# Expert weights loaded in 8 KB pieces, and TensorE in units of two slots, in a decoder block on one core

## The chip, the cores and the metric

The kernel runs on one core of a Trainium2 chip. The metric is the device time in microseconds of one execution; the number given for a kernel is the median of its runs. One execution was also recorded by the hardware profiler, and every row below is from that one.

## The reference

A decoder block on 256 tokens of width 2048 in float32: two attention branches, merged by gates, then a mixture of 32 experts. The change touches the experts alone:

```python
hn = rms_norm(x, g_moe[l]).reshape(t_tok, d)
...
for e in range(N_EXPERTS):
    y_e = (jax.nn.silu(hn @ w_up_gate[l, e]) * (hn @ w_up[l, e])) @ w_down[l, e]
    acc = acc + combine[:, e:e + 1] * y_e.astype(f32)
x = x + acc.reshape(b, s, d).astype(x.dtype)
return rms_norm(x, g_final)
```

`w_up_gate` and `w_up` hold 2048 rows of 512 numbers (2 KB a row) for each expert, `w_down` 512 rows of 2048 numbers (8 KB a row). That is 12 MB for an expert and 384 MB for all (1 MB is 1,048,576 bytes wherever loads are counted here; rates in GB/s are decimal). `combine` is zero but for two experts of each token.

## The kernel before

All weights pass through slots of 2 MB: four in the tile `ring`, and from the experts on four more, two in memory that is called `qkv` and two in `gates`. SyncE (its queue is SP in the rows) fills a slot by two DMAs of 1 MB (`fill`, line 328). Ahead of each slot it waits until the semaphore `slots_used` says that TensorE has done with what lay in it. So SyncE works its list in order, and TensorE in the same order; up to eight slots (16 MB) can be filled or on their way. The first eight expert slots are loaded while the dense part still runs; 368 MB are left to stream.

The experts go in eight turns of four (`SIDE`). For each expert of a turn up to 32 tokens are gathered, so that the four experts fill the 128 columns of TensorE side by side (`tile_position`). A turn is the function `experts(m)` on each engine, and takes 24 slots:

- Sixteen slots for the up stage. Slot k holds 128 rows of `w_up_gate` and of `w_up`, each for four experts; a DMA is one matrix, 128 partitions by 4 experts by 512 numbers, in pieces of one row (2 KB). Partition p holds row 128k + p. TensorE waits for each half (`wait_half`), does four matmuls with it (line 734), and frees the slot after eight.
- Between them `gather(q)` (line 712) multiplies the normed tokens by the 0/1 matrix `pick`, VectorE multiplies the result by `g_moe` and writes it as `xgT` (line 1184).
- The act step: ScalarE's silu (L887), VectorE's product (L1189), four transposes (L740) and a copy (L889).
- Eight slots for the down stage, two for each block of 512 columns of the result (line 751). After each block ScalarE or VectorE copies it out of PSUM (L893, L1193), `combine_block` (line 701) spreads it back over the tokens, VectorE adds it to `x_cols` (L1196) and ScalarE sums its squares (L898).

The next turn's `gather(0)` waits for all eight additions of the turn and for the new `pick` (L1175, `picks_made`). After the last turn come the final norm (L1218) and eight stores. Ahead of the first turn ScalarE writes the normed tokens in four blocks (L880), and TensorE waits in `gather` for the blocks that it reads (`normed_made`).

Of the kernel before, what the change touches and what calls it, by code (L numbers as in the profile page):

```python
# [30 lines left out]
P = 128  # L31
# [16 lines left out]
def decoder_block(nc, x, positions, g_mix, w_in, w_gate, lambda_params, g_subln, w_br_diff,  # L48
# [19 lines left out]
    PAIR = 2  # L68
    GROUPS = NE // SIDE
# [13 lines left out]
    with ctx:  # L83
# [29 lines left out]
        normed = part(qkv_flat, 0, TT, D)  # L113
        x2T = part(qkv_flat, 0, KD, T)
# [65 lines left out]
        g_moe_sb = sb("g_moe_sb", [P, KD])  # L180
        w_route = sb("w_route", [P, KD, NG + NE])
# [119 lines left out]
        up_d = [w[0].rearrange("(g e) (k p) n -> k g p e n", e=SIDE, p=P) for w in (w_up_gate, w_up)]  # L301
        down_d = w_down[0].rearrange("(g e) (f u p) (b n) -> b f u g p e n", e=SIDE, u=2, p=P, n=BLK)
# [15 lines left out]
        def _(sp):  # L318
# [16 lines left out]
            def expert_quarters(n, g, ahead=0):  # L335


                if n < KD:
                    return [w[n, ahead:][g] for w in up_d]
                n -= KD  # L340
                return [down_d[n // 2, n % 2, u, ahead:][g] for u in range(2)]
# [45 lines left out]
        def _(pool):  # L387
# [32 lines left out]
            with nc.allow_non_contiguous_dma("small vectors"):  # L420
                pool.dma_start(g_moe_sb[:], vec(g_moe)).then_inc(route_in, 16)
                pool.dma_start(w_route[:, :, 0:NG], w_group[0].rearrange("(k p) n -> p k n", p=P)).then_inc(route_in, 16)
                pool.dma_start(w_route[:, :, NG:], w_router[0].rearrange("(k p) n -> p k n", p=P)).then_inc(route_in, 16)
                pool.dma_start(b_route[:, 0:NG], b_group[0].partition_broadcast(P)).then_inc(route_in, 16)
                pool.dma_start(b_route[:, NG:], b_router[0].partition_broadcast(P)).then_inc(route_in, 16)
# [67 lines left out]
        def _(pe):  # L493
# [151 lines left out]
            for n in range(OUT_BLOCKS):  # L645
# [3 lines left out]
                for half in range(2):  # L649
                    m = 2 * n + half  # L650
                    if n == 0 and half == 0:
                        pe.wait_ge(mixed, 2 * OUT_BLOCKS - 1)
                        pe.wait_ge(mixT_made, OUT_BLOCKS)
                    wait_dense(m % RING, TURN_OUT + m // RING)
                    for k in range(KH):
                        for t in range(TT):
                            mm = pe.matmul(bank[pair + t][:], mixT[:, KH * half + k, t * P:(t + 1) * P],  # L657
                                           slot(m % RING)[:, k], start=(half == 0 and k == 0),
                                           stop=(half == 1 and k == KH - 1))
                    mm.then_inc(slots_used, 1)  # L660

                    if n == 0 and half == 0:
                        turn_mixed(OUT_BLOCKS - 1)
                        pe.wait_ge(mixT_made, 2 * OUT_BLOCKS)
                    if n and half == 0:
                        turn_x2(n - 1)
                    if n == 1 and half == 0:
                        pe.wait_ge(route_in, 16 * 5)
                    if 0 < n < OUT_BLOCKS - 1 and half == 1:
                        route_block(n - 1)  # L670
# [14 lines left out]
            def experts(m):  # L685

                def wait_half(n, q):
                    s = (n + RING) % MOE_RING
                    turns = m * MOE_TURNS + (n // MOE_RING + 1 + (TURN_MOE if s < RING else 0))
                    pe.wait_ge(slot_full[s][q], turns * 16)  # L690
                    return slot(s)[:, 4 * q:4 * q + 4]
# [12 lines left out]
                def gather(q):  # L704

                    if q % 2 == 0:
                        pe.wait_ge(normed_made, TT * (q // 2 + 1))
                    if q >= 2:
                        pe.wait_ge(xg_made, m * KH + q - 1)
                    for k in range(2):  # L710
                        for t in range(TT):
                            mm = pe.matmul(bank[2 + q % 2][:, k * P:(k + 1) * P],  # L712
                                           normed[:, t, (2 * q + k) * P:(2 * q + k + 1) * P],
# [4 lines left out]
                pe.wait_ge(added, m * 2 * TT * 2 + 1)  # L718
                gather(0)
                for k in range(KD):  # L720
                    if k % 2 and k < KD - 1:
                        gather(k // 2 + 1)
                    if k == 12:
# [4 lines left out]
                    if k % 2 == 0:  # L728
                        pe.wait_ge(xg_made, m * KH + k // 2 + 1)
                    for w in (1, 0):  # L730
                        weights = wait_half(k, w)
                        for j in range(SIDE):
                            c = slice(j * SLOTS, (j + 1) * SLOTS)
                            mm = pe.matmul(bank[w][c, :], xgT[:, k, c], weights[:, j],  # L734
                                           start=(k == 0), stop=(k == KD - 1),
                                           tile_position=(0, j * SLOTS))
                    mm.then_inc(slots_used, 1)
                pe.wait_ge(act_made, m + 1)
                for f in range(FF // P):
                    mm = pe.transpose(bank[4][:, f * P:(f + 1) * P], act_sb[:, 1, f * P:(f + 1) * P], ident[:])  # L740
# [3 lines left out]
                for n in range(2 * OUT_BLOCKS):  # L744
                    b = n // 2
                    for u in (1, 0):
                        weights = wait_half(KD + n, u)
                        f = 2 * (n % 2) + u
                        for j in range(SIDE):
                            c = slice(j * SLOTS, (j + 1) * SLOTS)  # L750
                            mm = pe.matmul(bank[4 + b][c, :], actT[:, f, c], weights[:, j],  # L751
                                           start=(f == 1), stop=(f == FF // P - 2),
                                           tile_position=(0, j * SLOTS))
                    mm.then_inc(slots_used, 1)
                    if b and n % 2 == 0:
                        combine_block(b - 1)
                combine_block(OUT_BLOCKS - 1)
# [12 lines left out]
        def _(act):  # L770
# [79 lines left out]
            act.wait_ge(route_in, 16 * 5)  # L850
# [18 lines left out]
            for b in range(OUT_BLOCKS):  # L869
# [9 lines left out]
                for t in range(TT):  # L879
                    act.activation(normed[:, t, b * BLK:(b + 1) * BLK], x_cols[:, t, b], ACT.Copy,  # L880
                                   scale=rstd[:, t:t + 1]).then_inc(normed_made, 1)

            def experts(m):
# [5 lines left out]
                act.activation(actT.rearrange("p a b -> p (a b)"), bank[4][:], ACT.Copy).then_inc(actT_made, 1)  # L889
                for b in range(OUT_BLOCKS):  # L890
                    if b % 2:
                        act.wait_ge(slots_used, m * LOADS + (RING + USED_MOE + KD + 2 * (b + 1)))
                        act.activation(y_sb[:, b * BLK:(b + 1) * BLK], bank[4 + b][:], ACT.Copy).then_inc(y_act, 1)  # L893
# [18 lines left out]
        def _(dve):  # L912
# [166 lines left out]
            for n in range(OUT_BLOCKS):  # L1079
# [4 lines left out]
                if n == 0:  # L1084
                    dve.wait_ge(route_in, 16 * 5)
# [77 lines left out]
            def experts(m, g):  # L1163
# [18 lines left out]
                for q in range(KH):  # L1182
# [3 lines left out]
                                      g_moe_sb[:, 2 * q:2 * q + 2].unsqueeze(2).broadcast_to([P, 2, P]),  # L1186
                                      ALU.mult).then_inc(xg_made, 1)
                dve.wait_ge(silu_made, m + 1)
                dve.tensor_tensor(act_sb[:, 1], act_sb[:, 0], bank[1][:], ALU.mult).then_inc(act_made, 1)  # L1189
                for b in range(OUT_BLOCKS):  # L1190
                    if b % 2 == 0:
                        dve.wait_ge(slots_used, m * LOADS + (RING + USED_MOE + KD + 2 * (b + 1)))
                        dve.tensor_copy(y_sb[:, b * BLK:(b + 1) * BLK], bank[4 + b][:]).then_inc(y_dve, 1)  # L1193
# [50 lines left out]
```

## Time and profile before

| what | value |
| --- | --- |
| median of 3 runs | 1926.03 us (1922.14 to 1926.17) |
| span of the profiled execution | 1927.8 us |
| TensorE matmuls busy | 1537.4 us, 80% of the span |
| VectorE / ScalarE / GpSimd busy | 242.9 / 213.4 / 35.6 us |
| mean granted TensorE clock | 0.870 |
| DMA | 526.22 MB (decimal), mean 273 GB/s |

Busy shares are averages over stages that differ: the table by slices shows which resource is near its top where. The profile has one execution; its span stands 1.8 us above the median of the runs.

### The profile page before, as it was taken

How to read it: one execution, taken by the hardware profiler on the slowest of the kernel's cores; microseconds unless marked ns; L12 is line 12 of the kernel's file. 1: busy time of each engine (PE TensorE's matmuls, PEld its weight loads, DVE VectorE, ACT ScalarE, POOL GpSimd, SP SyncE). 2: the span in 40 equal slices, each digit the busy share in tenths (PEclk: the TensorE clock that was granted, in tenths of full speed). 3: DMA queues.
4: the chain of work that ended last, by engine and by line, in shares of the span. 5: the costliest groups of instructions: out<-in, count | busy, mean ns of one | idle time of the engine just before them, and what ended most of it. 6: DMA issues, size and time to landing. Idle time of an engine off the chain costs nothing.

```text
span 1927.8 us, 15988 instructions
## 1 busy us (share of the span) xinstructions
PE 1537.4 (80%) x6021; PEld 590.1 (31%) x6021; DVE 242.9 (13%) x615; ACT 213.4 (11%) x436; POOL 35.6 (2%) x99
## 2 busy tenths in 40 slices
PE   5999999999999999988666666766666666666664
PEld 3444444454544444542121121121221211211211
DVE  2000000233332110020100100100100101001002
ACT  1000000223233000020100100101100001001001
POOL 1000000000000000000000000000000000000000
PEclk8999999999999999988677787877876877878877
DMA  8343434333333454639999999999999999999996
GB/s 264 139 168 137 170 135 171 134 131 131 131 131 131 148 201 174 228 144 375 338 376 377 364 387 386 364 386 369 371 387 356 371 385 352 383 381 350 387 385 223
DMA packets 266361, 526.22 MB, mean 273 GB/s; under 512 B 10608, under 2 KB 10912, under 8 KB 265952
## 3 DMA queue, kind: packets, MB, share of 16 engines
q1 hardware_dynamic: 263328, 524.32, 76.4%
q0 software_dynamic: 384, 1.37, 0.3%
q10 hardware_dynamic: 2624, 0.21, 0.1%
q8 instruction: 14, 0.23, 0.0%
q14 instruction: 11, 0.09, 0.0%
HBM read 523.77 MB, written 2.10 MB: 273 GB/s over the span
## 4 chain that ended last, share of the span: by engine, by line
PE 45%; SPq 40%; DMA 11%; issue 2%; DVE 1%; ACT 0%; DVEq 0%; ACTq 0%
SPq L328 40%; PE bank L536 29%; DMA ring<-in_w_up_gate 7%; PE bank L657 6%; PE bank L639 6%; DMA ring<-in_w_down 2%; PE bank L734 1%; DMA g_mix_sb<-in_g_mix 1%; DMA gates<-in_w_down 1%; DMA qkv<-in_w_up_gate 1%; PE bank L701 0%; PE bank L610 0%; PE bank L569 0%; PE bank L751 0%; PE bank L712 0%
## 5 line engine op out<-in xcount | busy, mean ns | idle before, releaser
L536 PE MATMUL bank<-ring,hT 128*128 128x512 f32 x1280 | 556.3, 593 | 15.5 <-DVE hT L951 15.5
L536 PEld LDWEIGHTS bank<-ring,hT 128*128 128x128 f32 x1280 | 241.8, 191 | 307.3 <-issue 306.9
L734 PE MATMUL bank<-ring,hT 128*32 128x512 f32 x1024 | 184.6, 809 | 114.8 <-DMA ring<-in_w_up_gate 61.6
L751 PE MATMUL bank<-ring,small_mem 128*32 128x512 f32 x512 | 85.3, 755 | 69.5 <-DMA ring<-in_w_down 69.5
L734 PE MATMUL bank<-gates,hT 128*32 128x512 f32 x512 | 81.7, 725 | 47.1 <-DMA gates<-in_w_up_gate 29.1
L657 PE MATMUL bank<-ring,hT 128*128 128x512 f32 x256 | 111.3, 593 | 0.7 <-ACT hT L848 0.7
L712 PEld LDWEIGHTS bank<-small_mem,qkv 128*128 128x128 f32 x512 | 83.3, 247 | 92.5 <-issue 92.5
L639 PE MATMUL bank<-ring,qkv 128*128 128x512 f32 x256 | 110.4, 592 | 0.0
L712 PE MATMUL bank<-small_mem,qkv 128*128 128x128 f32 x512 | 97.2, 348 | 15.9 <-DVEq L1177 15.9
L734 PE MATMUL bank<-qkv,hT 128*32 128x512 f32 x512 | 76.4, 704 | 34.3 <-DMA qkv<-in_w_up_gate 17.2
L701 PE MATMUL bank<-hT,small_mem 128*128 128x512 f32 x128 | 91.6, 854 | 5.8 <-ACT hT L893 5.8
L734 PEld LDWEIGHTS bank<-ring,hT 128*32 128x32 f32 x1024 | 24.4, 123 | 232.5 <-DMA ring<-in_w_up_gate 134.1
L1184 DVE TENSOR_TENSOR hT<-bank,g_moe_sb 128x256 f32<-128x256 f32 x64 | 27.2, 425 | 483.8 <-PE bank L712 483.8
L1196 DVE TENSOR_TENSOR x_tok<-x_tok,bank 128x512 f32<-128x512 f32 x64 | 44.0, 687 | 265.5 <-PE bank L701 265.5
L898 ACT ACTIVATE small_mem<-x_tok 128x512 f32<-128x512 f32 x64 | 40.3, 630 | 309.1 <-DVE x_tok L1196 306.7
L751 PE MATMUL bank<-gates,small_mem 128*32 128x512 f32 x256 | 42.1, 738 | 35.5 <-DMA gates<-in_w_down 35.5
L639 PEld LDWEIGHTS bank<-ring,qkv 128*128 128x128 f32 x256 | 48.4, 190 | 59.8 <-issue 59.8
L657 PEld LDWEIGHTS bank<-ring,hT 128*128 128x128 f32 x256 | 48.1, 190 | 58.9 <-issue 57.9
L751 PE MATMUL bank<-qkv,small_mem 128*32 128x512 f32 x256 | 48.5, 896 | 15.6 <-DMA qkv<-in_w_down 9.5
L701 PEld LDWEIGHTS bank<-hT,small_mem 128*128 128x128 f32 x128 | 31.4, 273 | 78.0 <-issue 64.2
L885 ACT ACTIVATE small_mem<-bank 128x256 f32<-128x256 f32 x8 | 3.1, 383 | 446.6 <-PE bank L726 446.6
L751 PEld LDWEIGHTS bank<-ring,small_mem 128*32 128x32 f32 x512 | 11.6, 119 | 132.1 <-DMA ring<-in_w_down 113.7
(201 smaller groups left out, 591.9 us busy)
## 6 DMA issues: line engine op xcount, KB each, us to landing
ring<-in_w_up SPq DMA_DIRECT2D x64, 1024.0 KB, 14.2
ring<-in_w_up_gate SPq DMA_DIRECT2D x64, 1024.0 KB, 14.4
ring<-in_w_down SPq DMA_DIRECT2D x64, 1024.0 KB, 16.7
ring<-in_w_in SPq DMA_DIRECT2D x48, 1024.0 KB, 7.3
ring<-in_w_gate SPq DMA_DIRECT2D x32, 1024.0 KB, 6.6
qkv<-in_w_up SPq DMA_DIRECT2D x32, 1024.0 KB, 14.2
qkv<-in_w_up_gate SPq DMA_DIRECT2D x32, 1024.0 KB, 14.3
gates<-in_w_up SPq DMA_DIRECT2D x32, 1024.0 KB, 14.4
```

Of the source, the lines that this page charges most:

```text
L328: sp.dma_start(dst, src).then_inc(slot_full[s][q], 16)
L536: mm = pe.matmul(bank[2 * j + t][:], hT[:, KH * half + k, t * P:(t + 1) * P], slot(s)[:, k], start=(step == 0 and k == 4 * q), stop=(step ...
L639: mm = pe.matmul(bank[pair + t][:], (sbT, diffT)[n % 2][:, k, t], slot(n % RING)[:, k], start=(k == 0), stop=(k == KH - 1))
L657: mm = pe.matmul(bank[pair + t][:], mixT[:, KH * half + k, t * P:(t + 1) * P], slot(m % RING)[:, k], start=(half == 0 and k == 0), stop=(h ...
L701: pe.matmul(bank[(2 + n) % 4][:], placeT[:, t * P:(t + 1) * P], y_sb[:, b * BLK:(b + 1) * BLK], start=True, stop=True).then_inc(combined, 1)
L712: mm = pe.matmul(bank[2 + q % 2][:, k * P:(k + 1) * P], normed[:, t, (2 * q + k) * P:(2 * q + k + 1) * P], pick[:, 0, t], start=(t == 0), ...
L734: mm = pe.matmul(bank[w][c, :], xgT[:, k, c], weights[:, j], start=(k == 0), stop=(k == KD - 1), tile_position=(0, j * SLOTS))
L751: mm = pe.matmul(bank[4 + b][c, :], actT[:, f, c], weights[:, j], start=(f == 1), stop=(f == FF // P - 2), tile_position=(0, j * SLOTS))
L885: act.activation(placeT, bank[5][:, 0:T], ACT.Copy).then_inc(placeT_made, 1)
L898: act.activation(squares, x_cols[:, t, b], ACT.Square, accum_out=ssq[:, t, b:b + 1])
L1184: dve.tensor_tensor(xgT[:, 2 * q:2 * q + 2], bank[2 + q % 2][:, 0:2 * P].rearrange("p (k s) -> p k s", k=2), g_moe_sb[:, 2 * q:2 * q + 2]. ...
L1196: dve.tensor_tensor(x_cols[:, t, b], x_cols[:, t, b], bank[(2 + TT * b + t) % 4][:], ALU.add).then_inc(added, 1)
```

## The change

The rows of a matrix are dealt to the partitions in another way, so that what a partition gets from one DMA is 8 KB in one piece of memory. In `w_up` and `w_up_gate` partition p now holds rows 16p to 16p + 15; a DMA brings four of them, of one matrix, for one expert. In `w_down` partition p holds rows 4p to 4p + 3, and a DMA brings one whole row for one expert. A DMA is still 1 MB and a slot 2 MB, but a slot now holds two experts. So TensorE takes two slots at once (`wait_pair`): all four experts, four k steps, one matrix, 16 matmuls; only the unit's last k step frees the two slots. The order of the k steps follows the memory: the contraction sums the same rows in another grouping, so `normed`, `g_moe` and the act transposes are read in the matching order (`normed_rows`, `g_moe_rows`, the act columns in steps of four). A turn is now eight units up (`w_up` and then `w_up_gate` of each four k steps) and four units down. In the down stage all four column blocks stay open in PSUM over the four units, and the four copies, the four `combine_block`s and the additions follow the last unit. `gather` comes in twos, and the first waits for all of `normed`.

```diff
-        up_d = [w[0].rearrange("(g e) (k p) n -> k g p e n", e=SIDE, p=P) for w in (w_up_gate, w_up)]
-        down_d = w_down[0].rearrange("(g e) (f u p) (b n) -> b f u g p e n", e=SIDE, u=2, p=P, n=BLK)
+        up_d = [w[0].rearrange("(g h q) (p j k) n -> j h q g p (k n)", h=2, q=2, p=P, k=QUAD)
+                for w in (w_up_gate, w_up)]
+        down_d = w_down[0].rearrange("(g h q) (p f) n -> f h q g p n", h=2, q=2, p=P)
...
                 if n < KD:
-                    return [w[n, ahead:][g] for w in up_d]
+                    return [up_d[1 - n // 2 % 2][n // 4, n % 2, q, ahead:][g].unsqueeze(1) for q in range(2)]
                 n -= KD
-                return [down_d[n // 2, n % 2, u, ahead:][g] for u in range(2)]
+                return [down_d[n // 2, n % 2, q, ahead:][g].unsqueeze(1) for q in range(2)]
...
+                pool.dma_start(g_moe_rows[:], g_moe.rearrange("a (p k) -> (a p) k", p=P)).then_inc(route_in, 16)
...
-                def wait_half(n, q):
-                    s = (n + RING) % MOE_RING
-                    turns = m * MOE_TURNS + (n // MOE_RING + 1 + (TURN_MOE if s < RING else 0))
-                    pe.wait_ge(slot_full[s][q], turns * 16)
-                    return slot(s)[:, 4 * q:4 * q + 4]
+                def wait_pair(n):
+                    found = []
+                    for h in range(2):
+                        s = (n + h + RING) % MOE_RING
+                        turns = m * MOE_TURNS + ((n + h) // MOE_RING + 1 + (TURN_MOE if s < RING else 0))
+                        for q in range(2):
+                            pe.wait_ge(slot_full[s][q], turns * 16)
+                            found.append(slots[s].rearrange("p (q k n) -> p q k n", q=2, n=BLK)[:, q])
+                    return found
...
-                    if q % 2 == 0:
-                        pe.wait_ge(normed_made, TT * (q // 2 + 1))
...
-                            mm = pe.matmul(bank[2 + q % 2][:, k * P:(k + 1) * P],
-                                           normed[:, t, (2 * q + k) * P:(2 * q + k + 1) * P],
+                            mm = pe.matmul(bank[2 + q % 2][:, k * P:(k + 1) * P], normed_rows[:, t, 2 * q + k],
...
                 pe.wait_ge(picks_made, m + 1)
                 pe.wait_ge(added, m * 2 * TT * 2 + 1)
+                pe.wait_ge(normed_made, TT * OUT_BLOCKS)
                 gather(0)
-                for k in range(KD):
-                    if k % 2 and k < KD - 1:
-                        gather(k // 2 + 1)
-                    if k == 12:
+                gather(1)
+                for n in range(0, KD, 2):
+                    quad, w = n // 4, 1 - n // 2 % 2
+                    if n == 12:
                         pe.wait_ge(places_made, m + 1)
                         for t in range(TT):
                             mm = pe.transpose(bank[5][:, t * P:(t + 1) * P], pick[:, 1, t], ident[:])
                         mm.then_inc(place_turned, 1)
-                    if k % 2 == 0:
-                        pe.wait_ge(xg_made, m * KH + k // 2 + 1)
-                    for w in (1, 0):
-                        weights = wait_half(k, w)
+                    if w:
+                        pe.wait_ge(xg_made, m * KH + 2 * (quad + 1))
+                    elif n < KD - 2:
+                        gather(2 * quad + 2)
+                        gather(2 * quad + 3)
+                    weights = wait_pair(n)
+                    for kk in range(QUAD):
+                        k = QUAD * quad + kk
                         for j in range(SIDE):
                             c = slice(j * SLOTS, (j + 1) * SLOTS)
-                            mm = pe.matmul(bank[w][c, :], xgT[:, k, c], weights[:, j],
+                            mm = pe.matmul(bank[w][c, :], xgT[:, k, c], weights[j][:, kk],
                                            start=(k == 0), stop=(k == KD - 1),
                                            tile_position=(0, j * SLOTS))
-                    mm.then_inc(slots_used, 1)
+                            if kk == QUAD - 1 and j % 2:
+                                mm.then_inc(slots_used, 1)
                 pe.wait_ge(act_made, m + 1)
                 for f in range(FF // P):
-                    mm = pe.transpose(bank[4][:, f * P:(f + 1) * P], act_sb[:, 1, f * P:(f + 1) * P], ident[:])
+                    mm = pe.transpose(bank[4][:, f * P:(f + 1) * P],
+                                      act_sb[:, 1].rearrange("p (r f) -> p f r", f=FF // P)[:, f], ident[:])
                 mm.then_inc(act_turned, 1)
                 pe.wait_ge(actT_made, m + 1)
                 pe.wait_ge(placeT_made, m + 1)
-                for n in range(2 * OUT_BLOCKS):
-                    b = n // 2
-                    for u in (1, 0):
-                        weights = wait_half(KD + n, u)
-                        f = 2 * (n % 2) + u
+                for f in range(FF // P):
+                    weights = wait_pair(KD + 2 * f)
+                    for b in range(OUT_BLOCKS):
                         for j in range(SIDE):
                             c = slice(j * SLOTS, (j + 1) * SLOTS)
-                            mm = pe.matmul(bank[4 + b][c, :], actT[:, f, c], weights[:, j],
-                                           start=(f == 1), stop=(f == FF // P - 2),
+                            mm = pe.matmul(bank[4 + b][c, :], actT[:, f, c], weights[j][:, b],
+                                           start=(f == 0), stop=(f == FF // P - 1),
                                            tile_position=(0, j * SLOTS))
-                    mm.then_inc(slots_used, 1)
-                    if b and n % 2 == 0:
-                        combine_block(b - 1)
-                combine_block(OUT_BLOCKS - 1)
+                            if b == OUT_BLOCKS - 1 and j % 2:
+                                mm.then_inc(slots_used, 1)
+                for b in range(OUT_BLOCKS):
+                    combine_block(b)
...
-                    act.activation(normed[:, t, b * BLK:(b + 1) * BLK], x_cols[:, t, b], ACT.Copy,
-                                   scale=rstd[:, t:t + 1]).then_inc(normed_made, 1)
+                    rows = slice(b * BLK // KD, (b + 1) * BLK // KD)
+                    act.activation(normed_rows[:, t, :, rows], x_cols[:, t, b].rearrange("p (r k) -> p k r", k=KD),
+                                   ACT.Copy, scale=rstd[:, t:t + 1]).then_inc(normed_made, 1)
...
+                act.wait_ge(slots_used, m * LOADS + (RING + USED_MOE + LOADS))
+                for b in range(1, OUT_BLOCKS, 2):
+                    act.activation(y_sb[:, b * BLK:(b + 1) * BLK], bank[4 + b][:], ACT.Copy).then_inc(y_act, 1)
                 for b in range(OUT_BLOCKS):
-                    if b % 2:
-                        act.wait_ge(slots_used, m * LOADS + (RING + USED_MOE + KD + 2 * (b + 1)))
-                        act.activation(y_sb[:, b * BLK:(b + 1) * BLK], bank[4 + b][:], ACT.Copy).then_inc(y_act, 1)
...
-                                      g_moe_sb[:, 2 * q:2 * q + 2].unsqueeze(2).broadcast_to([P, 2, P]),
+                                      g_moe_rows[:, 2 * q:2 * q + 2].unsqueeze(2).broadcast_to([P, 2, P]),
```

On TensorE, from the start of the first expert turn (L712 is `gather`, L734 the up products, and each row counts matmuls as written; the trace counts each one twice), the order before is:

```order
L712 MATMUL bank<-small_mem,qkv 128x128 x4
L729 ISA
L690 ISA
L734 MATMUL bank<-qkv,hT 32x512 x8
L712 MATMUL bank<-small_mem,qkv 128x128 x4
L734 MATMUL bank<-qkv,hT 32x512 x8
L729 REGISTER_ALU
L734 MATMUL bank<-gates,hT 32x512 x8
```

and of the changed kernel (L719 is `gather`, L745 the up products):

```order
L719 MATMUL bank<-small_mem,qkv 128x128 x8
L736 ISA
L698 ISA
L745 MATMUL bank<-qkv,hT 32x512 x16
L716 REGISTER_ALU
L719 MATMUL bank<-small_mem,qkv 128x128 x8
L745 MATMUL bank<-gates,hT 32x512 x16
```

Two gathers now stand ahead of the first products, and the first slots are free after 16 products where it was one slot after eight.

At the end of a turn, from the transposes of the act step on (L740; L751 are the down products, L701 is `combine_block`), TensorE before has:

```order
L740 MATMUL bank<-ident,small_mem 128x128 x4
L690 ISA
L751 MATMUL bank<-qkv,small_mem 32x512 x16
L751 MATMUL bank<-gates,small_mem 32x512 x8
L696 REGISTER_ALU
L701 MATMUL bank<-hT,small_mem 128x512 x2
L751 MATMUL bank<-gates,small_mem 32x512 x8
L690 ISA
L751 MATMUL bank<-ring,small_mem 32x512 x8
L701 MATMUL bank<-hT,small_mem 128x512 x2
L751 MATMUL bank<-ring,small_mem 32x512 x16
L696 REGISTER_ALU
```

and the changed kernel (L752, L762 and L710 in the same roles):

```order
L752 MATMUL bank<-ident,small_mem 128x128 x4
L698 ISA
L762 MATMUL bank<-qkv,small_mem 32x512 x16
L762 MATMUL bank<-gates,small_mem 32x512 x16
L698 ISA
L762 MATMUL bank<-ring,small_mem 32x512 x32
L705 REGISTER_ALU
L710 MATMUL bank<-hT,small_mem 128x512 x4
L705 REGISTER_ALU
L710 MATMUL bank<-hT,small_mem 128x512 x4
```

The four combines, which stood between the blocks, now all follow the last product.

## Rows read from the trace of the kernel before

**Rows 1.** The page: busy share by engine; queue q1; time by slices.

```profile
PE 1537.4 (80%) x6021; PEld 590.1 (31%) x6021; DVE 242.9 (13%) x615; ACT 213.4 (11%) x436; POOL 35.6 (2%) x99
...
PEclk8999999999999999988677787877876877878877
GB/s 264 139 168 137 170 135 171 134 131 131 131 131 131 148 201 174 228 144 375 338 376 377 364 387 386 364 386 369 371 387 356 371 385 352 383 381 350 387 385 223
...
q1 hardware_dynamic: 263328, 524.32, 76.4%
```

**Rows 2.** Stretches: us, their length, busy us per engine, clock, DMA share, GB/s.

```profile
866.00:1908.00 1042.00, 696.48 (x3714) 193.82 (x3713) 91.61 (x176) 84.16 (x174) 0.00 (x0) 0.78 1.03 370
1110.00:1190.00 80.00, 53.14 (x310) 15.13 (x302) 2.97 (x7) 1.67 (x2) 0.00 (x0) 0.79 1.05 387
1190.00:1204.00 14.00, 7.76 (x48) 1.96 (x44) 1.38 (x2) 1.19 (x2) 0.00 (x0) 0.74 1.05 387
1204.00:1218.00 14.00, 9.26 (x40) 2.10 (x44) 1.38 (x2) 2.04 (x5) 0.00 (x0) 0.74 1.00 308
1218.00:1234.00 16.00, 12.41 (x48) 2.77 (x40) 2.75 (x4) 1.90 (x5) 0.00 (x0) 0.71 1.04 386
```

**Rows 3.** Waits of TensorE, 1000 to 1900 us: total, times, longest.

```profile
PE bank L734 <- DMA ring<-in_w_up_gate: 56.8, 50, 1.7
```

**Rows 4.** In order of time, 1160 to 1180 us: two of SP's issues.

```profile
1165.63 2.38 SPq L328 DMA_DIRECT2D ring<-in_w_up  x1
...
1171.91 4.58 SPq L328 DMA_DIRECT2D ring<-in_w_up_gate  x1
```

**Rows 5.** In order of time, start of the program: SP's first issues.

```profile
0.87 0.87 SPq L321 DMA_DIRECT2D x_tok<-in_x  x2
```

**Rows 6.** Stretches while the 8 KB rows of x land.

```profile
3.00:5.00 2.00, 0.00 (x0) 0.00 (x0) 0.00 (x0) 0.00 (x0) 1.87 (x8) 1.00 1.02 414
4.00:5.00 1.00, 0.00 (x0) 0.00 (x0) 0.00 (x0) 0.00 (x0) 0.87 (x5) 1.00 1.05 434
4.00:7.00 3.00, 0.94 (x5) 0.97 (x6) 0.00 (x0) 1.05 (x1) 2.20 (x6) 1.00 1.04 386
```

**Rows 7.** In order of time, the first expert turn, TensorE, ACT, DVE, SP.

```profile
856.26 2.54 ACT L880 ACTIVATE qkv<-x_tok,rstd 128x512 f32<-128x512 f32 x4
...
859.14 2.05 PE L712 MATMUL bank<-small_mem,qkv 128*128 128x128 f32 x8 [3.11 <-DVEq L1177]
861.80 3.64 PE L734 MATMUL bank<-qkv,hT 128*32 128x512 f32 x16 [0.61 <-DVE hT L1184]
...
865.37 1.32 PE L712 MATMUL bank<-small_mem,qkv 128*128 128x128 f32 x8
865.63 0.37 SPq L328 DMA_DIRECT2D qkv<-in_w_up  x1
...
866.62 1.92 PE L734 MATMUL bank<-qkv,hT 128*32 128x512 f32 x16
```

**Rows 8.** A later turn: its act step, and the next turn's start.

```profile
1190.09 0.60 ACT L887 ACTIVATE small_mem<-bank 128x512 f32<-128x512 f32 x1 [20.53 <-PE bank L734]
...
1193.35 4.49 PE L751 MATMUL bank<-qkv,small_mem 128*32 128x512 f32 x24 [0.76 <-ACT small_mem L889]
...
1240.88 1.13 PE L712 MATMUL bank<-small_mem,qkv 128*128 128x128 f32 x8 [1.82 <-DVEq L1177]
...
1242.62 1.92 PE L734 MATMUL bank<-qkv,hT 128*32 128x512 f32 x16 [0.61 <-DVE hT L1184]
```

**Rows 9.** In order of time, the last blocks of w_down to the end.

```profile
1905.75 3.78 PE L701 MATMUL bank<-hT,small_mem 128*128 128x512 f32 x4
...
1909.46 2.27 PE L751 MATMUL bank<-ring,small_mem 128*32 128x512 f32 x16
...
1912.46 1.98 PE L701 MATMUL bank<-hT,small_mem 128*128 128x512 f32 x4 [0.73 <-ACT hT L893]
...
1919.05 5.39 DVE L1218 SCALAR_TENSOR_TENSOR qkv<-x_tok,rstd,small_mem 128x512 f32<-128x512 f32 x8
```

More of the change, by code:

```diff
@@ L68, in decoder_block @@
     PAIR = 2
+    QUAD = 4
     GROUPS = NE // SIDE
@@ L113, in decoder_block @@
         normed = part(qkv_flat, 0, TT, D)
+        normed_rows = part(qkv_flat, 0, TT, KD, P)
         x2T = part(qkv_flat, 0, KD, T)
@@ L180, in decoder_block @@
         g_moe_sb = sb("g_moe_sb", [P, KD])
+        g_moe_rows = sb("g_moe_rows", [P, KD])
         w_route = sb("w_route", [P, KD, NG + NE])
@@ L667, in _ @@
                     if n == 1 and half == 0:
-                        pe.wait_ge(route_in, 16 * 5)
+                        pe.wait_ge(route_in, 16 * 6)
                     if 0 < n < OUT_BLOCKS - 1 and half == 1:
@@ L849, in _ @@
                                ACT.Copy).then_inc(mixT_made, 1)
-            act.wait_ge(route_in, 16 * 5)
+            act.wait_ge(route_in, 16 * 6)
             for n in range(OUT_BLOCKS):
@@ L1084, in _ @@
                 if n == 0:
-                    dve.wait_ge(route_in, 16 * 5)
+                    dve.wait_ge(route_in, 16 * 6)
                 if n == OUT_BLOCKS - 1:
@@ L1189, in experts @@
                 dve.tensor_tensor(act_sb[:, 1], act_sb[:, 0], bank[1][:], ALU.mult).then_inc(act_made, 1)
+                dve.wait_ge(slots_used, m * LOADS + (RING + USED_MOE + LOADS))
+                for b in range(0, OUT_BLOCKS, 2):
+                    dve.tensor_copy(y_sb[:, b * BLK:(b + 1) * BLK], bank[4 + b][:]).then_inc(y_dve, 1)
                 for b in range(OUT_BLOCKS):
-                    if b % 2 == 0:
-                        dve.wait_ge(slots_used, m * LOADS + (RING + USED_MOE + KD + 2 * (b + 1)))
-                        dve.tensor_copy(y_sb[:, b * BLK:(b + 1) * BLK], bank[4 + b][:]).then_inc(y_dve, 1)
                     for t in range(TT):
```

## The prediction

> **What bounds the kernel now.** I read the page first. TensorE is busy for 80% of the span, but the line by slices splits the run in two: up to about 870 us TensorE is at its top and the DMAs move 131 to 260 GB/s; from there to 1908 us the granted clock falls from 1.0 to 0.8 on average and the rate stays between 350 and 387 GB/s [rows 1]. The second part is the experts, and the change touches that part only. The stretches say what limits it: over 1042 us the DMA engines are busy throughout (a share over 1, since packets of an engine overlap) and bring 370 GB/s, which is the 368 MB that are left to stream. TensorE has work for 696 us of it. In an undisturbed piece of the up stage, 1110 to 1190 us, the rate is 387 GB/s [rows 2]. TensorE's largest wait in the experts, 56.8 us, is for weights in `ring` [rows 3]. SyncE's issues of one DMA last 2.38 to 4.58 us there [rows 4], against 0.37 us where the queue is empty [rows 7]: it stands at a full queue. So the bound is the rate of the stream. At 387 GB/s, 1 MB takes 2.71 us, and 368 MB (386 MB decimal) take 997 us; the 45 us up to 1042 are spent at lower rates. Such a place is 1204 to 1218 us, 308 GB/s between two stretches at 387 and 386 [rows 2]. There the loads pass to the third column block of `w_down`, the last of one block still landing. In 14 us it loses 14 x (1 - 308/387) = 2.9 us.
>
> **The change, part by part.** *The stream in 8 KB pieces.* Bytes and DMAs stay the same in number and size; pieces fall from 512 to 128 a DMA. The trace has one load of such pieces, that of x: 2 DMAs of 1 MB, rows of 8 KB, issued at 0.87 us [rows 5]. While they land, the trace shows 434 GB/s in its best microsecond, 414 over 2 us, and 386 over the 3 us that take in the join of the two DMAs [rows 6]. 386 is what 2 KB pieces reach, so it is one bound: no gain. 434 is the other. I take 414, the longest stretch without that join, as a stream in a full queue shows no such joins now. 386 MB at 414 GB/s are 932 us instead of 997: **-65 us**. With 434 it is -108, with 386 about 0 (+2).
>
> *The losses beside it.* The 45 us stay in the sum. The new order steps otherwise through memory (8 KB of every 32 KB, four passes over a matrix), which may remove the place above, as `w_down` is no more read by column blocks, or add such places. Bounds: -45 if all are gone, and for more see the first rival.
>
> *The start of the first turn.* The first free slot lets SyncE issue at 865.63 us, after a gather (2.05 us), a wait of 0.61 and 8 products, 3.64 us at the lower of the two levels, 1.2 GHz; the next 8 take 1.92, at 2.4 [rows 7]. Now two gathers (2.05 + 1.32), the same step through VectorE (0.6) and 16 products (3.64 + 1.92) end at 859.14 + 9.5 = 868.7. The stream starts **3 us** later. The gather also waits for all of `normed`, whose last four copies end at 856.26 + 2.54 = 858.8, ahead of the gather at 859.14, so this costs nothing while a copy in the new layout takes the same time. At twice the time it would be +5 us: four copies stand ahead of the routing's exponentials and four behind, 2.5 us each [rows 7]. I take 0.
>
> *Freeing slots in pairs.* In the stream it is covered by the ring. A unit is 4 MB, 10.1 us at 414 GB/s, and the ring holds four. Its 16 products take 2 x 1.92 = 3.8 us at the full clock, 2 x 3.64 = 7.3 at the low one [rows 7]. The place with least cover is the turn's end. Let the last unit land at 0. Products to 3.8 (7.3), a copy and a wait, 0.7, four combines of 1.98 (3.78) [rows 9], 1.8 us to the gather, two gathers of 1.13 (2.05) [rows 7, 8], 0.6 to the products, and 3.8 (7.3): the next unit's slots are free at 21 us, or at 37 at the low clock. The DMAs want them once the three units after it and one in the slot just freed have landed, at 4 x 10.1 = 40. So nothing waits; SyncE gets 3 us for issues of 0.37. If this cover were gone, each late microsecond would count seven times.
>
> *The tail.* Before, the last data land at about 1908 us, the last products run 1909.46 to 1911.7, the last combine starts at 1912.46, and the program ends 15.3 us after that start [rows 9]. Now the last unit has 16 products (3.8 to 7.3), then the copy (0.7), three more combines ahead of the last (3 x 1.98 to 3 x 3.78), and the same 15.3. That is 25.7 to 34.6 us from landing to end, instead of 19.8. TensorE comes from a wait, and then works without a break, so I take 5.5 for the products and the full clock after them: 27.4, **+8 us**; bounds +6 and +15.
>
> *The rest.* One more DMA of 8 KB on GpSimd's queue, long before its use; strided reads in four transposes a turn, inside an act step that now takes 3.3 us in all (1190.09 to 1193.35) [rows 8]. Even at twice that it lies within the 10 us to the next unit's landing.
>
> Sum against the profiled execution: 1927.8 - 65 + 3 + 8 = 1874 us. That execution stands 1.8 above the median, so 1872 for a median.
>
> **The rivals.** *A. New address steps cost what the old one did (slower).* What decides is the place in [rows 2]: one step of loads to other columns cost 2.9 us, while the steps inside the up stage and those of 1 MB inside a column block, 1190 to 1204 us, cost nothing. Now each of the 92 streamed units is such a step, 8 KB further in every 32 KB. If each loses 2.9 us, the losses are 267 instead of 45: 1872 + 222 = 2094. It decides against the change from (54 + 45)/92 = 1.1 us a unit. Against it: a piece of 8 KB takes both column halves in one go, and most kinds of step that the trace has run at 387 [rows 2]. [...]
>
> *B. Only a small fixed cost per piece is saved.* If x's 414 is partly chance of the window, the middle between it and 386 is 400 GB/s: 965 us, -32, and 1905 in all. The Trainium skill ("DMA: Bandwidth & Descriptors", section "Why small descriptors are slow (HBM only)") gives about 3 cycles a packet beside 32 B a cycle, 67 against 64 for 2 KB and 259 against 256 for 8 KB, a rate 3.4% up; as an estimate from it, 387 becomes 400.
>
> *C. The stream doesn't get faster at all.* 386 both ways [rows 2, 6]: 1926 + 2 + 11 = 1939.
>
> *D. The losses go too.* At 414 GB/s and none of the 45 us: 1827.
>
> *E. TensorE at the low clock.* It now waits some 4 to 6 us and then works in one run. Even now the granted clock is 0.78 in the stream [rows 2]. All at the low level, a turn is 12 x 7.3 + 8 x 2.05 + 4 x 3.78 [rows 7, 9] and some 7 for the act step and the turn's end [rows 8], 126 us. The stream's turn is (932 + 45) x 48/368 = 127: equal. So it would cost at most some microseconds a turn, 1872 + 8 x 1.5 = 1884. The Trainium skill ("TensorE: Matmul & The Clock Gate", section "HAM oscillation — how this bites in real kernels") speaks against such a rhythm of a wait and a burst in each tile; here the trace's 0.78 shows it in part already.
>
> **How the numbers follow.** My sum has 0.50, A 0.12 (0.10 of it slower, the rest a small loss of that kind), B 0.13, C 0.05, D 0.12, E 0.08. The prediction is 1872 us. The range goes from 1824, which takes in D, or the upper rate in part (the 434 would give 1829 with all losses kept), to 1915, which takes in B, E and a long tail; it leaves out C and most of A, and what lies below D, together about 0.2. A measurement of this kernel can tell about 0.2%, 4 us, from no change. Faster: all but C and A's greater part, 0.83; same 0.02; slower 0.15.
>
> **What would show it.** Right: rate in the up stage near 414 GB/s, a turn of 48 MB in about 127 us instead of 136 (1042 x 48/368), the span's start of the stream near 869, some 27 us from the last landing to the end, and SyncE's issues short, with its waits now for TensorE's slots. Wrong if the up stage, undisturbed before, shows dips at each unit (A); if it runs smoothly at 387 or 400 (C, B); or if the DMA share falls under 1 at a turn's end, which means that the ring ran empty.

## The result, and the profile after

The changed kernel takes 1819.45 us (median of 4 runs, 1818.68 to 1821.51), against 1926.1 us before: 0.946 of the time, 95% interval 0.9443 to 0.9477 (the two medians alone give 0.945). It is 107 us faster, twice what I forecast and 4.6 us under my range. The profiled execution has a span of 1818.1 us; before it was 1927.8.

From the page of the changed kernel, the lines that answer to [rows 1]:

```profile
PE 1443.0 (79%) x6021; PEld 616.0 (34%) x6021; DVE 242.1 (13%) x615; ACT 216.1 (12%) x436; POOL 36.1 (2%) x100
...
PEclk8999999999999999998878879788797787977987
...
GB/s 246 177 143 139 170 152 138 162 117 138 138 138 138 127 178 158 185 231 162 332 422 422 422 422 422 422 422 422 422 421 422 422 422 422 422 422 422 422 421 193
...
q1 hardware_dynamic: 115872, 524.32, 72.5%
```

Two things are to be seen in the line of rates. It is higher, 422 instead of at most 387, and it is flat: before it went up and down between 338 and 387 (the prediction says 350, but one slice of [rows 1] stands at 338). The bytes of q1 are the same, in fewer packets. The stretches of the changed kernel (us, length, busy us of PE, PEld, DVE, ACT, POOL, clock, DMA share, GB/s), the whole stream first, then a piece of one up stage, then a turn's end with the start of the next:

```profile
872.00:1788.00 916.00, 590.70 (x3664) 212.99 (x3662) 86.28 (x168) 79.95 (x165) 0.00 (x0) 0.83 1.01 421
1000.00:1080.00 80.00, 47.44 (x290) 14.58 (x282) 1.54 (x3) 2.86 (x4) 0.00 (x0) 0.78 1.01 422
1190.00:1250.00 60.00, 41.64 (x268) 17.20 (x269) 10.50 (x21) 8.15 (x19) 0.00 (x0) 0.89 1.01 422
```

Against [rows 2], the stream takes 916 us instead of 1042, and no stretch of it is slower than another. The start of the first turn, in order of time:

```profile
859.08 4.27 ACT L892 ACTIVATE qkv<-x_tok,rstd 128x512 f32<-128x512 f32 x4
...
863.50 3.76 PE L719 MATMUL bank<-small_mem,qkv 128*128 128x128 f32 x16 [6.38 <-ACT qkv L892]
...
868.07 3.64 PE L745 MATMUL bank<-qkv,hT 128*32 128x512 f32 x32 [0.82 <-DVE hT L1196]
...
871.87 2.11 SPq L332 DMA_DIRECT2D qkv<-in_w_up  x4
```

Beside [rows 7]: the four copies last 4.27 us, not 2.54, and TensorE's wait now ends with them. The first 16 products (32 records) take 3.64 us, as long as eight took at the lower clock before; here they run at the full one. A turn's end:

```profile
1193.80 6.15 PE L762 MATMUL bank<-ring,small_mem 128*32 128x512 f32 x32 [3.94 <-DMA ring<-in_w_down]
...
1200.79 7.13 PE L710 MATMUL bank<-hT,small_mem 128*128 128x512 f32 x16 [0.84 <-DVE hT L1204]
...
1209.75 2.02 PE L719 MATMUL bank<-small_mem,qkv 128*128 128x128 f32 x16 [1.82 <-DVEq L1189]
1212.64 3.64 PE L745 MATMUL bank<-qkv,hT 128*32 128x512 f32 x32 [0.88 <-DVE hT L1196]
...
1216.44 1.98 SPq L332 DMA_DIRECT2D qkv<-in_w_up  x4
```

The last unit's wait ends at 1193.8, and SyncE can fill the next unit's slots 22.6 us later, while the DMAs keep their 422 GB/s. At that place four issues take 1.98 us together; over most of a turn SyncE still stands at a full queue, with 8.46 us for four (from 1170.19 us, for one). And the tail, which answers to [rows 9]:

```profile
1790.28 6.58 PE L762 MATMUL bank<-ring,small_mem 128*32 128x512 f32 x32 [3.48 <-DMA ring<-in_w_down]
...
1797.69 7.13 PE L710 MATMUL bank<-hT,small_mem 128*128 128x512 f32 x16 [0.84 <-DVE hT L1204]
...
1809.51 5.39 DVE L1230 SCALAR_TENSOR_TENSOR qkv<-x_tok,rstd,small_mem 128x512 f32<-128x512 f32 x8
```

The data end at about 1788 us and the program at 1818.1: a tail of 30 us, before 19.8. So the account of the two spans is: start +6 (first issue into a freed slot at 871.87, before 865.63), stream -126, tail +10, together -110, and the spans differ by 109.7. The medians differ by 107: the span of the profiled execution stood 1.8 us above the median before and stands 1.4 us under it now.

### The profile page after: what moved, and what is told of

Same layout as the page of the kernel before. It is cut to its first block, busy times and chain, and to the rows that moved or that the text cites. A ratio compares the mean times of both kernels' runs of the same rounds, so it can differ in the third digit from the quotient of the medians.

```text
span 1818.1 us, 16038 instructions
## 1 busy us (share of the span) xinstructions
PE 1443.0 (79%) x6021; PEld 616.0 (34%) x6021; DVE 242.1 (13%) x615; ACT 216.1 (12%) x436; POOL 36.1 (2%) x100
## 4 chain that ended last, share of the span: by engine, by line
PE 54%; DMA 39%; SPq 5%; DVE 1%; issue 1%; ACT 1%; DVEq 0%; ACTq 0%
PE bank L541 30%; DMA ring<-in_w_up_gate 24%; DMA ring<-in_w_down 13%; PE bank L662 6%; PE bank L644 6%; PE bank L745 5%; SPq L332 4%; PE bank L762 3%; DMA g_mix_sb<-in_g_mix 1%; PE bank L719 0%; ACT qkv L892 0%; PE bank L615 0%; PE bank L574 0%; PE bank L710 0%; DVE qkv L1230 0%
## 5 line engine op out<-in xcount | busy, mean ns | idle before, releaser
L745 PE MATMUL bank<-ring,hT 128*32 128x512 f32 x1024 | 157.5, 770 | 114.0 <-DMA ring<-in_w_up_gate 67.4
L762 PE MATMUL bank<-ring,small_mem 128*32 128x512 f32 x512 | 98.4, 939 | 63.3 <-DMA ring<-in_w_down 63.3
L745 PEld LDWEIGHTS bank<-ring,hT 128*32 128x32 f32 x1024 | 44.0, 136 | 215.7 <-issue 215.6
L745 PE MATMUL bank<-qkv,hT 128*32 128x512 f32 x512 | 69.4, 690 | 38.7 <-DMA qkv<-in_w_up 32.0
L745 PE MATMUL bank<-gates,hT 128*32 128x512 f32 x512 | 71.3, 707 | 23.1 <-DMA gates<-in_w_up_gate 23.1
L719 PE MATMUL bank<-small_mem,qkv 128*128 128x128 f32 x512 | 67.2, 286 | 19.1 <-DVEq L1189 12.8
L762 PE MATMUL bank<-gates,small_mem 128*32 128x512 f32 x256 | 47.4, 909 | 41.9 <-DMA gates<-in_w_down 41.9
L719 PEld LDWEIGHTS bank<-small_mem,qkv 128*128 128x128 f32 x512 | 61.2, 196 | 44.9 <-issue 44.9
L762 PEld LDWEIGHTS bank<-ring,small_mem 128*32 128x32 f32 x512 | 24.7, 162 | 136.2 <-issue 136.2
L1196 DVE TENSOR_TENSOR hT<-bank,g_moe_rows 128x256 f32<-128x256 f32 x64 | 27.2, 425 | 289.1 <-PE bank L719 289.1
L710 PE MATMUL bank<-hT,small_mem 128*128 128x512 f32 x128 | 57.1, 599 | 6.7 <-DVE hT L1204 6.7
L762 PE MATMUL bank<-qkv,small_mem 128*32 128x512 f32 x256 | 37.6, 740 | 17.1 <-DMA qkv<-in_w_down 17.1
L745 PEld LDWEIGHTS bank<-qkv,hT 128*32 128x32 f32 x512 | 20.1, 124 | 82.5 <-issue 82.5
```

The costliest lines, as they stand in the source:

```text
L710: pe.matmul(bank[(2 + n) % 4][:], placeT[:, t * P:(t + 1) * P], y_sb[:, b * BLK:(b + 1) * BLK], start=True, stop=True).then_inc(combined, 1)
L719: mm = pe.matmul(bank[2 + q % 2][:, k * P:(k + 1) * P], normed_rows[:, t, 2 * q + k], pick[:, 0, t], start=(t == 0), stop=(t == TT - 1))
L745: mm = pe.matmul(bank[w][c, :], xgT[:, k, c], weights[j][:, kk], start=(k == 0), stop=(k == KD - 1), tile_position=(0, j * SLOTS))
L762: mm = pe.matmul(bank[4 + b][c, :], actT[:, f, c], weights[j][:, b], start=(f == 0), stop=(f == FF // P - 1), tile_position=(0, j * SLOTS))
L1196: dve.tensor_tensor(xgT[:, 2 * q:2 * q + 2], bank[2 + q % 2][:, 0:2 * P].rearrange("p (k s) -> p k s", k=2), g_moe_rows[:, 2 * q:2 * q + 2 ...
```

## The experiments

Each kernel was compared with the kernel before on its own chip; ratios are to that.

**2 KB pieces at the changed kernel's addresses.** What made the stream 126 us shorter: the piece, the order of addresses, or TensorE's units? In this kernel only the place in the slot differs: the two experts' rows are interleaved, so that no two rows of a piece stand side by side in SBUF.

```diff
+                    if src.shape[1] == 1:
+                        dst = slots[s].rearrange("p (k q n) -> p q k n", q=2, n=PIECE)[:, q]
+                        src = src.rearrange("p o (k n) -> p (o k) n", n=PIECE)
...
-                            found.append(slots[s].rearrange("p (q k n) -> p q k n", q=2, n=BLK)[:, q])
+                            found.append(slots[s].rearrange("p (k q n) -> p q k n", q=2, n=BLK)[:, q])
```

> The changed kernel, but each DMA of expert weights is written to SBUF in pieces of 2 KB (the slot holds its two experts interleaved), while it reads memory at the same addresses in the same order, and TensorE works in the same units. Theory 1 (the piece): both the rate and the dips hang on the size of a piece. Then the rate is 387 GB/s with dips like before's 45 us: the stream takes about 1042 us again and the kernel 873 + 1042 + 30 = 1945 us. Theory 2 (the path): 2 KB pieces cost the rate, but the dips came from stepping through column blocks and between unlike layouts, which are gone: smooth 387 GB/s, 873 + 997 + 30 = 1900 us. Theory 3 (the units of TensorE or the freeing of slots in pairs made the stream faster): 1819 us as the changed kernel.

Measured: 1901.8 us, ratio 0.988 (0.9862 to 0.9898). Its queue q1 moved 263328 packets, as many as before, so the pieces were of 2 KB. Its rates by slices:

```profile
GB/s 258 151 148 161 139 170 134 157 136 115 134 120 134 175 177 178 249 159 252 387 387 387 387 387 387 387 387 387 387 387 387 387 387 387 387 387 387 387 387 195
```

**4 KB pieces.** The same with two rows side by side (`PIECE = 1024`).

> As the run before, with pieces of 4 KB. If a piece costs a fixed time beside its bytes, then from 84.7 ns for 2 KB (387 GB/s over 16 engines) and 310.6 ns for 8 KB (422 GB/s) it is 9.4 ns a piece, and 4 KB take 160 ns: 410 GB/s, a stream of 941 us without dips and 1844 us in all (theory 2). With half of before's dips (theory 1): about 1866 us. If instead the rate depends on being over some size, 4 KB give 422 or 387.

Measured: 1847.23 us, ratio 0.9596 (0.9579 to 0.9613). The stretch from 880 to 1780 us of this kernel:

```profile
880.00:1780.00 900.00, 575.42 (x3476) 204.03 (x3476) 84.72 (x165) 78.76 (x163) 0.00 (x0) 0.80 1.03 410
```

Both came out as theory 2 has them, 1.8 and 3.2 us beside its numbers. With 2 KB pieces the new addresses run at a flat 387: the rate hangs on the piece, the dips on the way through memory, and TensorE's units, which are those of the changed kernel here, bring back neither. The three rates 387, 410 and 422 GB/s are 84.7, 159.8 and 310.6 ns for a piece on one of 16 engines (16 x 2048 bytes / 387 GB/s, and so on). If a piece costs a fixed time and a time for each KB, the first and the last make these 9.4 ns and 37.65 ns; that gives 160.0 ns for 4 KB, and 159.8 were measured.

**Only the up weights, only the down weights.** Each takes one half of the change, with the code of the other half as before.

```diff
-        down_d = w_down[0].rearrange("(g h q) (p f) n -> f h q g p n", h=2, q=2, p=P)
+        down_d = w_down[0].rearrange("(g e) (f u p) (b n) -> b f u g p e n", e=SIDE, u=2, p=P, n=BLK)
```

is how the rows are dealt in the first, and

```diff
-        up_d = [w[0].rearrange("(g h q) (p j k) n -> j h q g p (k n)", h=2, q=2, p=P, k=QUAD)
-                for w in (w_up_gate, w_up)]
+        up_d = [w[0].rearrange("(g e) (k p) n -> k g p e n", e=SIDE, p=P) for w in (w_up_gate, w_up)]
```

that of the second; TensorE's loops, the gather and the copies follow the side that each keeps.

> Only w_up and w_up_gate in 8 KB pieces and units of two slots; w_down as before, 2 KB pieces by column blocks. Up: 240 MB at 422 GB/s, 596 us. Down: 128 MB at 387 GB/s, 347 us, and its dips: before lost about 3.8 us a turn in the down stage, 30 us. Tail as before, 20 us. 873 + 596 + 347 + 30 + 20 = 1866 us by either theory if the dips belong to the down loads; 1836 if they came from the up loads or their meeting with the old pattern. The trace shows whether the dip still sits at the step to the third column block.

> Only w_down in whole rows of 8 KB; w_up and w_up_gate as before, pieces of 2 KB. Up: 240 MB at 387 GB/s, 650 us; down: 128 MB at 422 GB/s, 318 us; start as before 867, tail 30: 1865 us without dips (theory 2, the path by column blocks is gone). Theory 1: the 2 KB loads of up keep dips where they begin after another pattern, before about 1.3 us a turn, some 10 us more: 1875.

Measured: up only 1883.88 us (1880.34 to 1891.19), ratio 0.9791 (0.976 to 0.9822); down only 1867.41 us, ratio 0.9702 (0.9684 to 0.9719). In the first kernel, an up stage and the down stage behind it:

```profile
1100.00:1170.00 70.00, 44.80 (x270) 17.91 (x270) 5.76 (x14) 4.99 (x8) 0.00 (x0) 0.80 1.01 423
1175.00:1222.00 47.00, 29.78 (x168) 6.69 (x164) 4.82 (x7) 4.68 (x11) 0.00 (x0) 0.79 1.02 353
```

In the second, the same two:

```profile
1096.00:1160.00 64.00, 45.52 (x290) 14.46 (x282) 2.97 (x7) 1.67 (x2) 0.00 (x0) 0.82 1.05 387
1166.00:1200.00 34.00, 19.46 (x100) 5.20 (x96) 0.69 (x1) 1.19 (x2) 0.00 (x0) 0.60 1.01 422
```

The down stage alone has the dips: 353 GB/s by column blocks, though the up loads around it run at 423. I had put in 30 us for them and got 1866; the span of 1882.3 leaves 46 (1882 - 873 - 596 - 347 - 20), as many as the kernel before lost in its whole stream. With whole rows in the down stage nothing dips, in the up stage neither, whose 2 KB pieces were left as they were: 1867 us, beside the 1865 expected without dips and 1875 with some. So the dips came from how `w_down` was read. The trace of the kernel before agrees, looked at in stretches of 3 us: all its losses stand in the down stages, some 33 us of them around the step to the third column block (2.9 to 5.2 us a turn) and some 8 us where a down stage begins (0 to 3.3 us a turn), a second place that neither the prediction nor its one stretch at 308 GB/s has.

**The order of the columns.** The kernel before, with its four column blocks in another order, once 0, 2, 1, 3 and once 1, 0, 3, 2.

```diff
-                return [down_d[n // 2, n % 2, u, ahead:][g] for u in range(2)]
+                return [down_d[COLUMNS[n // 2], n % 2, u, ahead:][g] for u in range(2)]
```

> The kernel before, with the column blocks of w_down visited in the order 0, 2, 1, 3 (and the additions to match). Before, dips stand where the down stage begins and at its ninth load, the first of block 2; none at the fifth, the first of block 1. Theory P: a dip comes when 4 KB halves of the rows are read for the first time: then dips at the first and the fifth load and none at the ninth and thirteenth. Theory S: a dip comes with every step that changes the half (0 to 2, 2 to 1, 1 to 3): dips at the fifth, ninth and thirteenth, and the time grows by about 8 turns x 2 x 3 us, to 1974 us. Theory T: it has to do with the place in the turn (what TensorE or SBUF does then), not with the columns: the dip stays at the ninth, 1926 us.

> The kernel before with the column blocks of w_down in the order 1, 0, 3, 2 (additions to match). The order 0, 2, 1, 3 cost 77 us more and put dips all over the down stage. If what costs is a change of the 4 KB half, there is still one change in a turn, at the ninth load, and the time is before's, 1926 us. If what spares time is to read the next 2 KB in rising order, the steps 1 to 0 and 3 to 2 cost as well and the time is near 2000 us.

Measured: 0, 2, 1, 3 takes 2002.15 us, ratio 1.0396 (1.0373 to 1.042); 1, 0, 3, 2 takes 1928.1 us, ratio 1.0009 (0.9996 to 1.0023). The first kernel's down stage of one turn:

```profile
1200.00:1255.00 55.00, 30.46 (x136) 5.56 (x132) 4.81 (x7) 4.68 (x11) 0.00 (x0) 0.69 0.97 284
```

Theory S is right in kind and was priced too low: the loss is 45 + 77 = 122 us instead of 45, 2.7 times, for three changes of the half in a turn instead of one, and it is spread over the stage. Theories P and T have no more dips than before and fall. The other order agrees in its time, and its mean rate is that of the kernel before over the same 900 us, 371 GB/s:

```profile
880.00:1780.00 900.00, 595.48 (x3147) 163.01 (x3144) 79.60 (x151) 75.09 (x156) 0.00 (x0) 0.78 1.04 371
```

To go from one 2 KB column to its neighbour in the same 4 KB costs no more in falling than in rising order; to change between the two 4 KB halves of the rows does. The place of its dips is not the expected one alone: in one turn the rate is 353 GB/s from 1181 to 1256 us, from the first loads of the down stage on. So the cost of a change isn't a constant, and where it falls isn't explained.

**The distance of the pieces.** The kernel before, with the rows of `w_down` dealt to the partitions as in the changed kernel; pieces, column blocks and their order stay.

```diff
-        down_d = w_down[0].rearrange("(g e) (f u p) (b n) -> b f u g p e n", e=SIDE, u=2, p=P, n=BLK)
+        down_d = w_down[0].rearrange("(g e) (p f u) (b n) -> b f u g p e n", e=SIDE, u=2, p=P, n=BLK)
...
-                    mm = pe.transpose(bank[4][:, f * P:(f + 1) * P], act_sb[:, 1, f * P:(f + 1) * P], ident[:])
+                    mm = pe.transpose(bank[4][:, f * P:(f + 1) * P], act_sb[:, 1].rearrange("p (r f) -> p f r", f=FF // P)[:, f], ident[:])
```

> The kernel before, column blocks in their order and pieces of 2 KB, but the rows of w_down are dealt as in the changed kernel (partition p holds rows 4p to 4p + 3), so that the pieces of one DMA stand 32 KB apart instead of 8 KB. If the dips hang on the step between columns alone, they stay as they are: 1926 us. If they hang on the distance of the pieces, they change: none (about 30 us less, 1896) or more, as 2 KB out of every 32 KB are read (1950 or over).

Measured: 1886.14 us (2 runs), ratio 0.9785 (0.9745 to 0.9825), and no dip is left:

```profile
880.00:1780.00 900.00, 603.06 (x3306) 170.37 (x3304) 84.10 (x162) 77.81 (x161) 0.00 (x0) 0.80 1.05 387
```

That is 10 us less than the 1896 expected for no dips, as 41 us go and not 30. So the step between the halves is harmless with the pieces 32 KB apart, and costs with them 8 KB apart. The edit changes two things along with the distance: a DMA's pieces of one expert now lie over 4 MB of memory instead of 1 MB, and the next DMA of a block starts 8 KB further instead of 1 MB. The runs don't part these three. Two lines of code, with no larger pieces, bring 41 of the 107 us.

**The start and the tail.** Three versions of the changed kernel. In the first ScalarE copies in its old layout and TensorE reads every 16th column; in the second each block of the down stage is handed on when its own products are done; the third has both. Of each edit, one place on TensorE's side:

```diff
-                            mm = pe.matmul(bank[2 + q % 2][:, k * P:(k + 1) * P], normed_rows[:, t, 2 * q + k],
+                            mm = pe.matmul(bank[2 + q % 2][:, k * P:(k + 1) * P], normed[:, t].rearrange("p (r k) -> p k r", k=KD)[:, 2 * q + k],
```

```diff
+                        if f == FF // P - 1 and b < OUT_BLOCKS - 1:
+                            mm.then_inc(blocks_done, 1)
+                        if f == FF // P - 1 and b >= 2:
+                            combine_block(b - 2)
```

> The changed kernel, but ScalarE writes normed as before (contiguous copies), and the gather reads every 16th column of it as TensorE's stationary operand. In the changed kernel the eight copies take about 1.07 us each instead of 0.64, and the first gather starts at 863.5 instead of 859.1 us. If that copy is what makes the stream start late, the first issue moves from 871.9 to about 868 and the kernel is 4 us faster, 1815 us. If the strided weight load costs TensorE as much in the first gathers, or the start is set by another thing, 1819.

> The changed kernel, but in a turn's last unit each column block of the down stage is handed on as soon as its own products are done, and the combines of blocks 0 and 1 stand before and after the last block's products. In the last turn that hides the copies (0.8 us) and starts the additions earlier. If the tail is TensorE's work in sequence (16 products and 8 combines, 13.7 us) only the 0.8 us of waiting go and up to 1 us of the chain behind it: 1818 us. If the tail were set by the chain of additions and squares (8 x 0.86 us), which could then begin 4 us earlier, 1815.

> Both together. The start and the tail are far apart, so their gains add: 1814 us, and the fastest of all versions. Should each be worth nothing, 1819.

Measured: 1816.19 us (1815.21 to 1817.17), ratio 0.9429 (0.9415 to 0.9443); 1818.88 (1818.55 to 1820.72), 0.9447 (0.9433 to 0.9461); 1816.9 (1815.14 to 1818.46), 0.9435 (0.9421 to 0.945). The three intervals overlap, and that of the first ends where the changed kernel's begins. The third was expected at 1814 us and as the fastest; the two gains did not add. The first version's start:

```profile
857.49 2.54 ACT L891 ACTIVATE qkv<-x_tok,rstd 128x512 f32<-128x512 f32 x4
...
860.22 3.85 PE L719 MATMUL bank<-small_mem,qkv 128*128 128x128 f32 x16 [2.97 <-ACT qkv L891]
...
864.89 5.27 PE L745 MATMUL bank<-qkv,hT 128*32 128x512 f32 x32 [0.82 <-DVE hT L1195]
...
870.09 3.76 PE L719 MATMUL bank<-small_mem,qkv 128*128 128x128 f32 x16
870.32 2.11 SPq L332 DMA_DIRECT2D qkv<-in_w_up  x4
```

The copies are back at 2.54 us and the gather starts 3.3 us earlier than in the changed kernel, but in this execution the first products stay longer at the low clock, 5.27 us, and the second pair of gathers takes 3.76 us. SyncE issues at 870.32, 1.6 us earlier. By medians this version is the fastest, 3.3 us under the changed kernel, but the two were measured on different chips, where the kernel before differs by 1.2 us. On its own chip it is 2.7 us under the second version, with runs that don't overlap. A small gain is likely and not shown for certain; of the second version nothing can be told from no change. The first version shows one thing more: its gathers keep TensorE busy for 120.8 us instead of 67.2, and the time did not grow, so TensorE is not what bounds the stream.

## Why the prediction was wrong

Its likeliest case has the direction right and half of the size; by its own steps:

- *The bound is the stream's rate.* Right. What the experiments changed in the rate came back in the time, and 54 us more of gathers on TensorE did not. SyncE's issues, which I named as a sign, did not become short but for a turn's start; its waits for TensorE's slots did grow, to 107 us between 880 and 1780 us.
- *The rate with 8 KB pieces, 414 GB/s from the load of x.* Mis-sized: 422 in the stream, so the term is 997 - 914 = 83 us and not 65. The load of x was two DMAs long. Its 434 and 386 GB/s were the bounds on both sides, and 422 lies between.
- *"The 45 us stay in the sum."* This is the step that failed. They went, all but 2 us (916 measured, 914 at 422 GB/s). I had seen the place where the loss stood and that the change would not pass it any more, and still carried the loss over, because I had no price for the new way through memory. With this term and the one before, 1926 - 83 - 43 + 3 + 8 = 1811, and 1816 with the two small terms as measured. The 3 us up to 1819 are the other place of the median beside the profiled span. Rival D, which I gave 0.12, was the case, with the larger rate.
- *Rival A, every new step costs 2.9 us.* Wrong: none of the steps of 8 KB within 32 KB costs anything; they run at a flat 422 GB/s, and at a flat 387 with 2 KB pieces. A step was dear only where the 2 KB pieces of `w_down` stood 8 KB apart, as the last of the memory experiments shows.
- *Rival B, only a small fixed cost a piece.* The kind is right, the size not. By the estimate from the Trainium skill ("DMA: Bandwidth & Descriptors", section "Why small descriptors are slow (HBM only)") 387 would become 400; it became 422. (67/64 over 259/256 is 3.5%, not 3.4.)
- *The start, +3 us.* It was +6. I took nothing for the copies in the new layout and named +5 for twice the time. They take 4.27 us for four instead of 2.54, both groups of four stand ahead of the first gather, and it starts 4.4 us later. From there on I had +3 and it was +1.9, since all 16 products ran at the full clock, 3.64 us where I had 5.56. So the error would have been larger but for this luck.
- *The tail, +8 us.* It was +10, 30 us from landing to end where I had 27.4. The products start 2.3 us after the data end, which I had at 0, and took 6.58 us where I had 5.5; from the first combine to the end it was 20.4 us where I had 21.2.
- *The ring covers the pairwise freeing.* Right: 22.6 us at a turn's end, within the 21 to 37 of the working and far from 40, at a DMA share of 1.01.
- *Rival E, the clock.* Units take 5.3 to 6.6 us in the down stage, at a granted clock that moves between both levels; it is 0.83 over the stream, before 0.78. It cost nothing but the tail's part.

What stays open is why the rate falls just where 2 KB pieces stand 8 KB apart and the half changes, and why it also falls a little where some down stages begin. The runs show the condition, not the mechanism behind it. Nor do they show why the loss after three changes in a turn no longer stands as dips but fills the stage.

## What to carry to other kernels

In a kernel that is bound by its loads, read the rates by slices for two things: the level, which the piece set here, and the dips, which the way through memory set here. A dip that belongs to a pattern goes with the pattern; ask of every loss beside the base rate whether the change still passes its place. And try first what needs only another deal of rows to partitions: it can be a change of two lines.

## What the runs showed of the hardware

- 387, 410 and 422 GB/s for pieces of 2, 4 and 8 KB: as an estimate from these rates, a piece costs about 9.4 ns on its DMA engine besides 37.65 ns for each KB.
- 2 KB pieces 8 KB apart lose rate when the loads go to the other 4 KB half of the rows (284 GB/s over a down stage with three such changes), and not 32 KB apart, where the loads also step by 8 KB instead of 1 MB (387 throughout).
- Four ScalarE copies of 128x512 that read every 16th number and write runs of 32 took 4.27 us instead of 2.54. TensorE's gather with every 16th column as its stationary operand took 120.8 us over its 512 matmul records instead of 67.2.
